# Feed-forward gate and up: one 512-column matmul for the high weights times both parts of X

## What was changed

`xt_hi` and `xt_lo` become the halves of one tile `xt_both`. In gate and up one matmul of 512 columns multiplies `w_hi` by both parts of X: the first 256 columns of its PSUM bank get high x high, the last 256 get high x low. The third product, `w_lo` times `xt_hi`, is added to the first 256 columns. So each half `j` fills a bank of its own, gate in banks 0 and 1, up in banks 2 and 3, in every step, and TensorE waits for their sums (`g_sum`, `u_sum`) before it writes them again. ScalarE copies the last 256 columns of each bank out (`low_parts`), VectorE adds them to the first (`halves`); the scaling of the gate and the product of gate and up then read SBUF. The row of roots is computed in the middle of the first up unit. In the last step of a stage the gate's function is issued ahead of the up copies and sums.

```diff
@@ -234,8 +234,8 @@
         w_lo = sb("w_lo", [P, NSPLIT, UNIT], F32R)
 
         X = sb("X", [P, NT, D])
-        xt_hi = sb("xt_hi", [P, KD, S], F32R)
-        xt_lo = sb("xt_lo", [P, KD, S], F32R)
+        xt_both = sb("xt_both", [P, 2, KD, S], F32R)
+        xt_hi, xt_lo = xt_both[:, 0], xt_both[:, 1]
         proj = sb("proj", [P, NT, NS_IN])
         work = sb("work", [P, 2 * 2048])
         QT = sb("QT", [P, 16 * S])
@@ -295,6 +295,8 @@
         h_f = QT[:, 1024:1536]
         conv_y = QT[:, 1536:2560].rearrange("p (b n) -> p b n", b=2)
 
+        u_f, g_low, u_low = KT[:, 0:512], KT[:, 512:1024], KT[:, 1024:1536]
+
         g_scaled = QT[:, 2560:3584].rearrange("p (b n) -> p b n", b=2)
 
         qk = QT[:, :].rearrange("p (h s) -> p h s", s=S)
@@ -312,6 +314,7 @@
         sq_done, ms_done, rstd_done = sem("sq_done"), sem("ms_done"), sem("rstd_done")
         diag_done, row_ps, gs_done = sem("diag_done"), sem("row_ps"), sem("gs_done")
         xt_ps, xth, xtl = sem("xt_ps"), sem("xth"), sem("xtl")
+        g_sum, u_sum, gb_done, ub_done = sem("g_sum"), sem("u_sum"), sem("gb_done"), sem("ub_done")
         actg_done, mul_done, hh_done, hl_done = sem("actg_done"), sem("mul_done"), sem("hh_done"), sem("hl_done")
         cv_mid, cv_left, cv_done = sem("cv_mid"), sem("cv_left"), sem("cv_done")
         fc_in, fg_done = sem("fc_in"), sem("fg_done")
@@ -762,19 +765,22 @@
                     pe.wait_ge(lo_half, 1)
                 else:
                     pe.wait_ge(lo_done, on(u + 1, 6, i))
-                dst = bank[2 * (s % 2) + (0 if kind == "g" else 1)]
+                if s:
+                    pe.wait_ge(g_sum if kind == "g" else u_sum, on(f * STEPS + s, 2, i))
                 turn = TURN[f"n{FFN_NORM[f]}"]
                 for j in range(2):
+                    if s == 0 and kind == "u" and j == 1:
+                        row_of_rstd(f)
+                    dst = bank[(0 if kind == "g" else 2) + j]
+                    both = dst[:, :].rearrange("p (b n) -> p b n", b=2)
                     for k in range(KD):
                         if s == 0 and kind == "g" and j == 0:
                             pe.wait_ge(xtl, 8 * turn + k + 1)
                             if u == 0 and k == KD // 2:
                                 pe.wait_ge(lo_done, 1)
                         cols = slice(k * 256 + j * P, k * 256 + (j + 1) * P)
-                        o = dst[:, j * S:(j + 1) * S]
-                        pe.matmul(o, w_hi[:, sl, cols], xt_hi[:, k, :], start=(k == 0), stop=False)
-                        pe.matmul(o, w_hi[:, sl, cols], xt_lo[:, k, :], start=False, stop=False)
-                        ins = pe.matmul(o, w_lo[:, sl, cols], xt_hi[:, k, :], start=False, stop=(k == KD - 1))
+                        pe.matmul(both, w_hi[:, sl, cols], xt_both[:, :, k, :], start=(k == 0), stop=False)
+                        ins = pe.matmul(dst[:, 0:S], w_lo[:, sl, cols], xt_hi[:, k, :], start=False, stop=(k == KD - 1))
                 ins.then_inc(unit_used, 1)
 
             def ffn_down(f, s, i):
@@ -799,12 +805,8 @@
                 ins.then_inc(unit_used, 1)
 
             def triple(f, s, i):
-                if s >= 2:
-                    pe.wait_ge(mul_done, on(f * STEPS + s - 1, 2, i))
                 ffn_gu(f, "g", s, i)
                 ffn_gu(f, "u", s, i)
-                if s == 0:
-                    row_of_rstd(f)
                 if s:
                     ffn_down(f, s - 1, i)
 
@@ -1617,12 +1619,14 @@
                 for c in range(OUT_UNITS - 2):
                     split(U[f"mix{m}"] + c + NSPLIT)
 
-            def triple(f, s, i):
+            def low_parts(dst, first_bank, done):
+
+                for j in range(2):
+                    ins = act.activation(dst[:, j * S:(j + 1) * S], bank[first_bank + j][:, S:2 * S], ACT.Copy)
+                ins.then_inc(done, 1)
+
+            def gate_function(f, s, i):
                 par = s % 2
-                split(ffn_unit(f, "g", s) + NSPLIT, i)
-                last = s == STEPS - 1
-                if not last:
-                    split(ffn_unit(f, "u", s) + NSPLIT, i)
                 act.wait_ge(gs_done, on(f * STEPS + s + 1, 2, i))
                 if s >= 2:
                     act.wait_ge(mul_done, on(f * STEPS + s - 1, 2, i))
@@ -1636,6 +1640,21 @@
                                        ACT.Identity, scale=tap(l, 1, s, j, i), bias=tap(l, 3, s, j, i)).then_inc(cv_mid, 1)
                     act.wait_ge(cv_done, on(l * STEPS + s + 1, 2, i))
                     act.activation(act_g[:, par, :], conv_y[:, par, :], ACT.Gelu).then_inc(actg_done, 1)
+
+            def triple(f, s, i):
+                par = s % 2
+                act.wait_ge(unit_used, on(ffn_unit(f, "g", s) + 1, 6, i))
+                low_parts(g_low, 0, gb_done)
+                split(ffn_unit(f, "g", s) + NSPLIT, i)
+                last = s == STEPS - 1
+                if last:
+                    gate_function(f, s, i)
+                act.wait_ge(unit_used, on(ffn_unit(f, "u", s) + 1, 6, i))
+                low_parts(u_low, 2, ub_done)
+                if not last:
+                    split(ffn_unit(f, "u", s) + NSPLIT, i)
+                if not last:
+                    gate_function(f, s, i)
                 act.wait_ge(mul_done, on(f * STEPS + s + 1, 2, i))
                 act.activation(h_hi[:, par, :], h_f, ACT.Copy).then_inc(hh_done, 1)
                 if last:
@@ -2074,12 +2093,40 @@
                     split(u0 + c + NSPLIT)
                 update_x(1.0, 0, (1, 4, 6, 8)[m], u0 + OUT_UNITS - 1)
 
+            def halves(dst, first_bank, low, sums):
+
+                for j in range(2):
+                    half = slice(j * S, (j + 1) * S)
+                    ins = dve.tensor_tensor(dst[:, half], bank[first_bank + j][:, 0:S], low[:, half], ALU.add)
+                ins.then_inc(sums, 1)
+
             def scaled_gate(f, s, i):
                 par = s % 2
-                dve.wait_ge(unit_used, on(ffn_unit(f, "g", s) + 1, 6, i))
-                dve.tensor_tensor(g_scaled[:, par, :].rearrange("p (j n) -> p j n", j=2),
-                                  bank[2 * par][:, :].rearrange("p (j n) -> p j n", j=2),
-                                  rstd_row[:, :].unsqueeze(1).to_broadcast([P, 2, S]), ALU.mult).then_inc(gs_done, 1)
+                dve.wait_ge(gb_done, on(f * STEPS + s + 1, 2, i))
+                halves(g_scaled[:, par, :], 0, g_low, g_sum)
+                dve.wait_ge(g_sum, on(f * STEPS + s + 1, 2, i))
+                if s == 0:
+                    dve.wait_ge(row_ps, f + 1)
+                    link(dve.tensor_copy(rstd_row[:, :], bank[7][:, 0:S]))
+                g = g_scaled[:, par, :].rearrange("p (j n) -> p j n", j=2)
+                dve.tensor_tensor(g, g, rstd_row[:, :].unsqueeze(1).to_broadcast([P, 2, S]), ALU.mult).then_inc(gs_done, 1)
+
+            def convolved(f, s, i):
+                par = s % 2
+                if f < 4:
+                    return
+                l = f - 4
+                for j in range(2):
+                    y, g = conv_y[:, par, j * S:(j + 1) * S], g_scaled[:, par, j * S:(j + 1) * S]
+                    dve.wait_ge(cv_mid, on(2 * (l * STEPS + s) + 2, 4, i))
+                    dve.scalar_tensor_tensor(y[:, 1:S], g[:, 0:S - 1], tap(l, 0, s, j, i), y[:, 1:S], ALU.mult,
+                                             ALU.add).then_inc(cv_left, 1)
+                for j in range(2):
+                    y, g = conv_y[:, par, j * S:(j + 1) * S], g_scaled[:, par, j * S:(j + 1) * S]
+                    dve.wait_ge(cv_left, on(2 * (l * STEPS + s) + j + 1, 4, i))
+                    ins = dve.scalar_tensor_tensor(y[:, 0:S - 1], g[:, 1:S], tap(l, 2, s, j, i), y[:, 0:S - 1],
+                                                   ALU.mult, ALU.add)
+                ins.then_inc(cv_done, 1)
 
             def triple(f, s, i):
                 par = s % 2
@@ -2087,30 +2134,23 @@
                     scaled_gate(f, s, i)
                 split(ffn_unit(f, "g", s) + NSPLIT, i)
                 last = s == STEPS - 1
+                if s == 0:
+                    scaled_gate(f, s, i)
+                if last:
+                    convolved(f, s, i)
+                dve.wait_ge(ub_done, on(f * STEPS + s + 1, 2, i))
+                if f or s:
+                    dve.wait_ge(mul_done, on(f * STEPS + s, 2, i))
+                halves(u_f, 2, u_low, u_sum)
                 if not last:
                     split(ffn_unit(f, "u", s) + NSPLIT, i)
-                if s == 0:
-                    dve.wait_ge(row_ps, f + 1)
-                    link(dve.tensor_copy(rstd_row[:, :], bank[7][:, 0:S]))
-                    scaled_gate(f, s, i)
-                if f >= 4:
-                    l = f - 4
-                    for j in range(2):
-                        y, g = conv_y[:, par, j * S:(j + 1) * S], g_scaled[:, par, j * S:(j + 1) * S]
-                        dve.wait_ge(cv_mid, on(2 * (l * STEPS + s) + 2, 4, i))
```

(14 more changed lines are left out.)

## The program it belongs to

```python
def swiglu(x, w_gate, w_up, w_down):               # D_MODEL 1024, D_FF 2816
    return (jax.nn.silu(x @ w_gate) * (x @ w_up)) @ w_down
# h = h + 0.5 * swiglu(rms_norm(h, ffn_norm[...]), ...)

def channel_sublayer(x, n2, w_gu, cw, cb, w_dn):
    h = rms_norm_2(x, n2)
    g, u = jnp.split(h @ w_gu, 2, axis=-1)
    g = depthwise_conv_centred(g, cw, cb)           # three taps over tokens
    return x + (jax.nn.gelu(g, approximate=False) * u) @ w_dn
```

## Where the time went without the edit

| what | value |
|---|---|
| median of 3 runs | 1727.16 us (1727.09 to 1730.01) |
| the profiled execution | 1725.19 us, its span 1723.4 us |
| PE (TensorE matmul) busy | 1669.3 us, 97% of the span |
| DVE (VectorE) busy | 1051.7 us, 61% |
| ACT (ScalarE) busy | 847.3 us, 49% |
| chain that ended last, by engine | PE 87%, DVE 7%, ACT 3%, DMA 1% |
| mean granted TensorE clock | 0.987 |
| moved by DMA | 276.87 MB, mean 161 GB/s |

### Its profile

One profiled execution on the slowest core, in us unless ns is written; L12 is line 12 of the kernel. 1 busy time (PEld: TensorE's weight loads), 2 busy tenths in 40 slices (PEclk: granted clock), 3 DMA queues, 4 the chain that ended last, 5 costly groups with the idle time before them and its releaser, 6 DMA issues.

```text
span 1723.4 us, 28985 instructions
## 1 busy us (share of the span) xinstructions
PE 1669.3 (97%) x11743; PEld 1521.9 (88%) x11743; DVE 1051.7 (61%) x1364; ACT 847.3 (49%) x1204; POOL 115.3 (7%) x130
## 2 busy tenths in 40 slices
PE   7999998999999999998999999899999998999998
PEld 7999996899999999987689999887999998789997
DVE  5655656555456455578855555776766677676655
ACT  5434566534344434535754444665544467545443
POOL 0000010000001000131000000310000021110000
PEclk9999998999999999998999999999999999999999
DMA  7555452355554555432045544622555563245552
GB/s 254 218 174 193 154 188 75 130 214 193 176 189 172 181 185 188 175 126 98 2 159 173 193 175 166 172 98 97 176 192 180 185 166 128 84 162 179 181 190 84
DMA packets 42227, 276.87 MB, mean 161 GB/s; under 512 B 7057, under 2 KB 7970, under 8 KB 9250
## 3 DMA queue, kind: packets, MB, share of 16 engines
q1 hardware_dynamic: 40434, 271.00, 44.7%
q0 software_dynamic: 1712, 4.73, 1.4%
HBM read 274.66 MB, written 1.05 MB: 160 GB/s over the span
## 4 chain that ended last, share of the span: by engine, by line
PE 87%; DVE 7%; ACT 3%; DMA 1%; issue 1%; POOL 0%; SPq 0%; DVEq 0%; ACTq 0%
PE bank L794 21%; PE bank L775 15%; PE bank L777 15%; PE bank L776 15%; PE bank L723 3%; DVE w_lo L1851 2%; PE bank L930 2%; PE bank L931 1%; PE bank L932 1%; PE bank L682 1%; PE bank L683 1%; PE bank L684 1%; DMA raw<-in_stream 1%; PE bank L1046 1%; PE bank L982 1%
## 5 line engine op out<-in xcount | busy, mean ns | idle before, releaser
L1851 DVE TENSOR_TENSOR w_lo<-raw,w_hi 128x2048 fp32r<-128x2048 f32 (+1 forms) x254 | 580.3, 2286 | 365.9 <-ACT w_hi L1403 365.3
L1403 ACT ACTIVATE w_hi<-raw 128x2048 fp32r<-128x2048 f32 (+1 forms) x254 | 484.9, 1910 | 485.5 <-PE bank L777 392.5
L775 PE MATMUL bank<-xt_hi,w_hi 128*128 128x256 f32 x2112 | 600.6, 284 | 6.0 <-DVE xt_lo L1888 5.6
L777 PE MATMUL bank<-xt_hi,w_lo 128*128 128x256 f32 x2112 | 597.8, 283 | 0.0
L776 PE MATMUL bank<-xt_lo,w_hi 128*128 128x256 f32 x2112 | 597.8, 283 | 0.0
L775 PEld LDWEIGHTS bank<-xt_hi,w_hi 128*128 128x128 f32 x2112 | 405.0, 192 | 11.1 <-DVE w_lo L1877 3.9
L776 PEld LDWEIGHTS bank<-xt_lo,w_hi 128*128 128x128 f32 x2112 | 405.3, 192 | 2.5
L777 PEld LDWEIGHTS bank<-xt_hi,w_lo 128*128 128x128 f32 x2112 | 405.4, 192 | 0.0
L794 PE MATMUL bank<-w_hi,h_lo 128*128 128x512 f32 x528 | 208.5, 395 | 0.0
L794 PE MATMUL bank<-w_lo,h_hi 128*128 128x512 f32 x528 | 208.2, 394 | 0.0
L794 PE MATMUL bank<-w_hi,h_hi 128*128 128x512 f32 x528 | 208.1, 394 | 0.0
(11 more groups left out here) (345 smaller groups left out, 1974.5 us busy)
## 6 DMA issues: line engine op xcount, KB each, us to landing
raw<-in_stream SPq DMA_DIRECT2D x255, 1024.0 KB, 4.9
work<-in_rpb POOLq DMA_DIRECT2D x32, 64.0 KB, 6.3
X<-in_x SPq DMA_DIRECT2D x2, 512.0 KB, 4.5
prob<-in_cmp_w POOLq DMA_DIRECT2D x1, 1024.0 KB, 9.2
O<-in_cmp_w POOLq DMA_DIRECT2D x1, 1024.0 KB, 12.8
out<-X SPq DMA_DIRECT2D x1, 1024.0 KB, 4.0
cst<-in_consts SPq DMA_DIRECT2D x1, 712.0 KB, 10.3
O<-in_final_gain POOLq DMA_DIRECT2D x1, 512.0 KB, 5.9
```

Of the source, the lines that this page charges most:

```text
L775: pe.matmul(o, w_hi[:, sl, cols], xt_hi[:, k, :], start=(k == 0), stop=False)
L777: ins = pe.matmul(o, w_lo[:, sl, cols], xt_hi[:, k, :], start=False, stop=(k == KD - 1))
L1403: act.activation(to, src, ACT.Copy).then_inc(hi_done, 1)
L1851: dve.tensor_tensor(to, src, hi.bitcast(F32), ALU.subtract).then_inc(lo_done, 1)
```

## Timing with the edit

The edit saved 1.4% of the run time.

With the change the kernel takes 1702.6 us (median of 4 runs, 1702.03 to 1706.42) against 1728.36 us for the kernel before in the same comparison (4 runs, 1727.09 to 1730.01): a ratio of 0.9855, 95% interval 0.9837 to 0.9873, or 22 to 28 us less. The forecast was 1714 us, with a range of 1705 to 1725.

The account below looks back on a forecast made before the run. The prediction took TensorE's gapless instructions in the six feed-forward stages as the bound: 1727 us, less 15 for 2112 cheaper pairs, plus 2 for two possible stalls, gives 1714 us, range 1705 to 1725.

Parts of the forecast that it names:

- What bounds, and which way: Six feed-forward stages: TensorE's gapless instructions set the end; columns streamed stay the same, only the cost per instruction goes.
- the price of the pair: Gate and up: one 512- plus one 256-column matmul costs 0.352 us against 0.359 for three, 15 us off over 2112.
- the sum: Whole kernel: 1727 us, less 15 for the merged matmuls, plus 2 for possible stalls, makes 1714 us.
- The two places with a stall: Before the last down unit and at the row of roots mid-up: together 0.3 us a stage, 2 us in all.
- The sums beside TensorE: Gate and up: two ScalarE copies and two VectorE sums each, 0.9 us a set, hidden within 11 us.
- The rival: Gate and up: 512 columns over two pieces of X take 0.246 us, pair 0.366, about 1742 us; slower 0.10.

## Review

### Why the prediction was wrong in its size

**What bounds, and which way.** The prediction said that TensorE's instructions set the end in the feed-forward stages, and that only the cost per matmul goes, since the columns stay the same. That held. With the 512-column matmul cut back into two of 256 and all else of the change kept, the kernel took 1726.7 us against 1725.38 us before (ratio 0.9996, interval 0.9983 to 1.001), and gate and up of a step went back to 11.51 us. The main cause of the 25.8 us is thus that 2112 matmuls, each with its weight load, are no longer issued.

**The step that failed: the price of the pair.** The prediction added up the pair from matmuls that stand among their like: 232.5 ns for the one of 512 columns, taken from the down matmuls, and 119.8 ns for the remaining one of 256 columns. Together that is 352 ns against 359 ns for three, so 7.2 ns a pair and 15 us in all. Measured, 32 pairs take 11.10 us in every other step, 347 ns each, and 11.29 us in the steps between, 353 ns each. The short steps save some 13 ns a pair, the steps between some 7 ns, as forecast. Over the six stages this made 19.3 us (1134.76 to 1115.43), 9.2 ns for each of the 2112 pairs, where the sum had 15 for the pairs and 13 in all.

Why a pair is cheaper than its two parts is not settled, as two readings give the same sum. With gate and up cut to 512-column matmuls alone, 32 of them filled 7.43 us, a pitch of 227 ns, while down kept 233 ns; 227 and 119.8 make the 347 ns of the short steps, but not the 353 ns of the steps between. The starts inside the mixed stream say otherwise: in a short step the next matmul starts 230 to 233 ns after one of 512 columns, as in down, and only 112 to 118 ns after one of 256. No run separates the two.

The Trainium skill's page "TensorE: Matmul & The Clock Gate", section "Back-to-back issue gap", gives for a matmul that is isolated, without its weight load, the time of its columns at 2.4 GHz plus 2.5 ns, and says that in a stream with weight loads both set the spacing. By the 2.5 ns alone the estimate for 2112 matmuls fewer is 5 us. This kernel's stream has a weight load for each matmul, and its runs show more: the stages lost 9.2 ns for each matmul left out. The granted clock was 1.00 in the steps read here, the level of 2.4 GHz. By the Trainium skill's formula the columns alone are an estimated 106.7 ns for 256 and 213.3 for 512, and the measured pitches of 119.8 and 227 ns are 13 and 14 ns above that.

**The two places with a stall.** The prediction set aside 0.3 us a stage, 2 us in all, for the row of roots in the middle of up and for the longer chain ahead of the last down unit. The row made TensorE wait 0.58 us in the first stage and not at all in the other five, where gate and up of the first two steps took 0.38 to 0.73 us less than before. The last two down units took 0.09 us longer, and only in the two stages with a convolution. They would have been held up more: with the row and the last gate function and convolution put back to where they stood, TensorE stood 0.72 us for `h_lo` in the first of those stages, the pair of last down units took 0.87 us longer in each, and the kernel took 1707.66 us. So the earlier place of the gate function and convolution is worth some 1.7 us, and of the 2 us of the sum some 0.8 were there.

**The sums beside TensorE.** That the copies and sums hide was right: VectorE went from 1051.7 to 1149.6 us busy and ScalarE from 847.3 to 915.8, and neither shows as a wait of TensorE in a later step. The two copies of a unit take 0.66 us and the two sums 0.76 us, where the prediction had put 0.9 us on each.

**What ends it slower.** The rival was a 512-column matmul over two separate pieces of X at 246 ns, for 1742 us. The 227 ns above, and 230 to 233 ns in the mixed stream of a short step, refute it.

**What the stages don't account for.** 19.3 us of the 25.8 lie in the feed-forward stages. In the profiled executions another 3.7 us lie in the stretches between, where the code is the same. In two of these stretches the granted clock was a little higher after (0.97 for 0.96, 0.99 for 0.97) and TensorE busy 1.3 us less in each; in a third, 1.5 us shorter, the clock was 0.99 both times and one wait for ScalarE was 1.0 us instead of 2.5. These stretches took 566.6 to 574.5 us in the two kernels and three variants that share their code there, in no order by kind of change, so I take the 3.7 us for spread and not for the change; what moves them wasn't tried. The last 2.8 us are the difference between the gap of the profiled executions (1725.19 to 1702.22 us) and that of the medians. The kernel before alone ranged over 6.9 us in 13 runs (1724.5 to 1731.41). In those same measurements the variant with the merged matmuls in the order 512, 512, 256, 256 took 1703.97 us for 1725.38, 21.4 us less, and its stages were 22.7 us shorter in the trace, so there the stages account for all of it. Without the 3.7 and the 2.8 us the time would have been some 1709 us, inside the range. The range had left no room for a stage gain half larger than the 13 us of the sum together with this spread.

### What to carry to other kernels

When a change is worth a few ns a matmul, take the pitch from the same product and the same mix of widths: 512 columns alone cost 227 ns in one product of this kernel and 232.5 in another, a mixed pair 347 or 353 ns, and these differences are nearly as large as the gain that was forecast. Where TensorE is never idle and two matmuls have the same stationary side, one wide matmul in place of two saved 9.2 ns each time here, with the extra copies and sums hidden beside it. When a chain of small operations must finish within the last unit, issue ahead of it all that doesn't need that unit; here that was worth 0.87 us at each of two places.

### What the runs showed of the hardware

**Two rhythms of one code.** The 64 matmuls of gate and up run at one of two repeated patterns of starts, the 256-column matmul of a pair first: 113, 232, 118, 230 ns (693 for two pairs), or 113, 232, 118, 241, 120, 236 ns (1060 for three pairs). In the changed kernel they change with every step. In the stages 1, 2, 3, 5 and 6 the even steps are the short ones, in stage 4 the odd ones, with the same instructions; with the gate function, convolution and row of roots put back to their old places it is the odd ones in stages 1, 2, 3 and 5. So it belongs neither to a buffer nor to a place in the loop. It goes with the step before: in both kernels each long step of 11.29 us follows 24 down matmuls that took 5.56 us, and each short one of 11.10 us follows down matmuls that took 5.58 or 5.60 us, without exception in the 54 steps of each that a single down unit stands before. Grouped as 512, 512, 256, 256 all steps take 11.14 us. What makes the longer rhythm stays open.

**A floor under short matmuls.** In the kernel before, a projection has matmuls of 176 columns, with weight loads of 128 columns; the rows of one of its three lines, from the timeline of TensorE:

```profile
217.35 0.28 PE L683 MATMUL bank<-w_lo,xt_hi 128*128 128x176 f32 x1
...
219.70 0.28 PE L683 MATMUL bank<-w_lo,xt_hi 128*128 128x176 f32 x1
```

21 matmuls in 2.35 us are 112 ns each, at a granted clock of 1.00, the level of 2.4 GHz. By the formula of the Trainium skill's page "TensorE: Matmul & The Clock Gate", section "Back-to-back issue gap", the estimate for 176 columns is 73 ns and its fixed 2.5 ns. The same page of the Trainium skill, section "LDWEIGHTS (loading the stationary operand)", puts a load of 128 columns at 107 ns; the floor seen here is 5 ns above that. That the load is the reason was not tried. For 256 columns the load explains at most 3 of the 13 ns: in the same trace, also at a granted clock of 1.00, stand matmuls of 256 columns with weight loads of 48 columns:

```profile
764.15 0.28 PE L697 MATMUL bank<-xt_hi,w_lo 128*48 128x256 f32 x1
...
764.85 0.28 PE L697 MATMUL bank<-xt_hi,w_lo 128*48 128x256 f32 x1
```

Six of them start in 0.70 us, 117 ns each, against 120 ns in the steady stream with loads of 128 columns.

**Neighbours.** In a stream of 256-column matmuls the pitch is 120 ns, after a first eight of 116 to 125 ns. In turn with 512-column ones it is 112 to 120 ns, and 112 to 117 ns from the first to the second of two 256-column matmuls that stand side by side between 512-column ones.
